# MLP weight pieces of 1 MB fetched two to a DMA into neighbouring slots of the ring

## The edit

w_up and w_down are laid out in HBM so that two consecutive pieces stand side by side: 128 rows of 16 KB. One DMA brings both into two neighbouring slots and raises the semaphore of the first of them; both pieces wait for that one. The ring for these is ten pairs of slots in the order of `TWO_SLOTS` (20 slots; slot 14 holds only the w_out piece n = 14). The w_out pieces stay single; n = 15, which went to slot 0, now goes to slot 17. The first four twos (n = 16 to 23) are issued ahead of the load of `xr`, where single pieces up to n = 24 were before.

```diff
--- before.py
+++ after.py
@@ -115,7 +115,8 @@
 MIXED_EARLY = APAIRS + CPAIRS
 MIXED_AFTER = (3, 5, 7, 9, 11, 12, 13, 14, 16)
 FIRST_SLOTS = (0, 11, 12, 13, *range(1, 11), RING2)
-SLOTS_IN_TURN = (*FIRST_SLOTS[:MIXED_EARLY], *range(RING2 + 1, RING2 + FREED_EARLY), *FIRST_SLOTS[MIXED_EARLY:], *range(RING2 + FREED_EARLY, SLOTS2))
+LAST_OUT_SLOT = RING2 + FREED_EARLY - 1
+TWO_SLOTS = ((12, 13), (0, 1), (2, 3), (4, 5), (15, 16), (6, 7), (8, 9), (10, 11), (17, 18), (19, 20))
 PIECE2 = 2048
 
 
@@ -137,12 +138,19 @@
 
 def slot2(n):
 
-    return FIRST_SLOTS[n] if n < len(FIRST_SLOTS) else SLOTS_IN_TURN[(n - len(FIRST_SLOTS)) % SLOTS2]
+    if n < KT:
+        return FIRST_SLOTS[n] if n < len(FIRST_SLOTS) else LAST_OUT_SLOT
+    return TWO_SLOTS[(n - KT) // 2 % len(TWO_SLOTS)][n % 2]
+
+
+def signal2(n):
+
+    return slot2(n) if n < KT else slot2(n - n % 2)
 
 
 def turn2(n):
 
-    return sum(1 for m in range(n) if slot2(m) == slot2(n))
+    return sum(1 for m in range(n - n % 2 if n >= KT else n) if signal2(m) == signal2(n) and (m < KT or m % 2 == 0))
 
 
 def before(n, slot_of):
@@ -477,7 +485,8 @@
         U = f2(D // 2)
         H = f2(KT * T).rearrange("p (b i h t) -> p b i h t", b=2, i=4, h=2)
         rectified_s, hid = (row_turning, aside[:, PIECE2:PIECE2 + 512]), (aside[:, PIECE2 + 512:PIECE2 + 1024], f2(512))
-        raw2 += [f2(PIECE2) for _ in range(FREED_EARLY - 1 + FREED_LATE)]
+        more2 = f2((FREED_EARLY - 1 + FREED_LATE) * PIECE2)
+        raw2 += [more2[:, PIECE2 * b:PIECE2 * b + PIECE2] for b in range(FREED_EARLY - 1 + FREED_LATE)]
         st2, mv2, both2, dev2, var2, rs2 = f2(12), f2(2), f2(2), f2(1), f2(1), f2(1)
         hscl, hshf = f2(KT), f2(KT)
         second.close()
@@ -562,9 +571,13 @@
             else:
                 eng.wait_ge(rawld[slot1(n)], 16 * turn1(n) + 16)
 
+        def two_slots(slot):
+            base, at = (ring2, slot) if slot < RING2 else (more2, slot - RING2 - 1)
+            return base[:, PIECE2 * at:PIECE2 * at + 2 * PIECE2]
+
         def wait_piece2(eng, n):
-            rows = ROWS_WHOLE // RINGW if ROWS_FROM <= slot2(n) < ROWS_FROM + RINGW else 0
-            eng.wait_ge(rawld2[slot2(n)], 16 * (rows + turn2(n)) + 16)
+            rows = ROWS_WHOLE // RINGW if ROWS_FROM <= signal2(n) < ROWS_FROM + RINGW else 0
+            eng.wait_ge(rawld2[signal2(n)], 16 * (rows + turn2(n)) + 16)
 
         def length(n):
 
@@ -793,8 +806,7 @@
 
             last = BPAIRS - 1
 
-            def piece2(n):
-                kind, e, x = SECOND[n]
+            def slot_free(n):
                 slot, prior = slot2(n), before(n, slot2)
                 if prior is not None:
                     sp.wait_ge(used2, prior + 1)
@@ -804,12 +816,16 @@
                     ready(sp, ("rc", last), ("tr", last, 2), ("nk", last, 2))
                 elif slot >= RING2 + FREED_EARLY:
                     ready(sp, ("y", last))
-                to = raw2[slot]
-                if kind == "up":
-                    sp.dma_start(to, w_up[e, x]).then_inc(rawld2[slot], 16)
-                else:
-                    row = MIXER_ORDER[x] if kind == "out" else 8 * e + x
-                    sp.dma_start(to, (w_out if kind == "out" else w_down)[row]).then_inc(rawld2[slot], 16)
+
+            def out_piece(n):
+                slot_free(n)
+                sp.dma_start(raw2[slot2(n)], w_out[MIXER_ORDER[n]]).then_inc(rawld2[slot2(n)], 16)
+
+            def two_pieces(n):
+                kind, e, x = SECOND[n]
+                slot_free(n)
+                slot_free(n + 1)
+                sp.dma_start(two_slots(slot2(n)), (w_up if kind == "up" else w_down)[e, x // 2]).then_inc(rawld2[slot2(n)], 16)
 
             for j in range(1, BPAIRS):
                 if j > 3:
@@ -828,18 +844,20 @@
                         scatter(last)
                         features_stored(sp)
                     for n in ((), (), (0,), (1, 2), (3,))[j]:
-                        piece2(n)
+                        out_piece(n)
                 elif j == last:
                     there(sp, ("bk", last - 1, 4))
                     there(sp, ("at", last - 1, 2))
                     ready(sp, ("rr", last - 1, 0))
                     sp.wait_ge(R["rows"], ROWS_WHOLE)
                     for n in range(4, RING2):
-                        piece2(n)
+                        out_piece(n)
             load_late(last)
 
-            for n in range(RING2, RING2 + 1 + MIXED_EARLY):
-                piece2(n)
+            for n in range(RING2, KT):
+                out_piece(n)
+            for n in range(KT, KT + 8, 2):
+                two_pieces(n)
             ready(sp, ("inv", last, 2), ("gk", last, 2), ("rr", last, 0))
             there(sp, ("at", last, 2))
             there(sp, ("bk", last, 4))
@@ -847,8 +865,8 @@
             there(sp, ("zz", last, 2))
             there(sp, ("w", last, 2))
             sp.dma_start(lncol, small_lncol).then_inc(E["columns"], 16)
-            for n in range(RING2 + 1 + MIXED_EARLY, N2):
-                piece2(n)
+            for n in range(KT + 8, N2, 2):
+                two_pieces(n)
             for b in range(2):
                 sp.wait_ge(E["final"], b + 1)
                 sp.dma_start(out[:, 512 * b:512 * b + 512], xr[:, 512 * b:512 * b + 512]).then_inc(E["stored"], 16)
@@ -2380,8 +2398,8 @@
         wvu=np.stack([moving(cols(4, 512)), moving(cols(0, 512))]),
         wrg=wide(np.concatenate([cols(b0, 6 * P), cols(b0 + 20, P)], 1), RGW),
         w_out=a["w_out"][0].reshape(KT, P, D),
-        w_up=a["w_up"][0].reshape(8, 2, P, EFF, 1024).transpose(3, 0, 2, 1, 4).reshape(EFF, 8, P, PIECE2),
-        w_down=a["w_down"][0].reshape(DFF // P, P, D),
+        w_up=a["w_up"][0].reshape(4, 4, P, EFF, 1024).transpose(3, 0, 2, 1, 4).reshape(EFF, 4, P, 2 * PIECE2),
+        w_down=a["w_down"][0].reshape(EFF, 4, 2, P, D).transpose(0, 1, 3, 2, 4).reshape(EFF, 4, P, 2 * PIECE2),
         small_both=np.concatenate([np.eye(P), head, strict], 1),
         small_masks=masks,
         small_lncol=np.concatenate([by_column(a[n][0], KT) for n in ("ln1_g", "ln1_b", "ln2_g", "ln2_b")], 1),
```

## What the kernel has to compute

```python
        mix_l = jnp.matmul(jnp.concatenate([ya_l, yb_l, yc_l], axis=-1), w_out[l])
        xl = layer_norm(ALPHA * xl + g1 * mix_l, ln1_g[l], ln1_b[l])
        xl = layer_norm(ALPHA * xl + g2 * sq_relu_mlp(xl * (1.0 + sc2) + sh2, w_up[l], w_down[l]),
                        ln2_g[l], ln2_b[l])
```

## The kernel as it stood

| | |
|---|---|
| time, median of 3 (lowest to highest) | 1486.21 us (1479.73 to 1490.47) |
| span of the profiled execution (the times above are those of the runs; no separate one is given for it) | 1477.3 us, core 7; all cores 1453.7 to 1477.3 |
| TensorE matmul busy | 1235.0 us (84%) |
| VectorE, ScalarE, GpSimd busy | 591.4 (40%), 291.8 (20%), 364.7 us (25%) |
| moved by DMA | 357.51 MB, mean 242 GB/s |
| w_up, w_down, w_out pieces | 64, 64 and 16 DMAs of 1024.0 KB; median 32.6, 32.9, 24.1 us from issue to landing |
| chain that ended last, whole span | PE 39%, DMA 32%, POOL 15% |

### One profiled run, no edit

One profiled execution on the slowest core, in us unless ns is written; L12 is line 12 of the kernel. 1 busy time (PEld: TensorE's weight loads), 2 busy tenths in 40 slices (PEclk: granted clock), 3 DMA queues, 4 the chain that ended last, 5 costly groups with the idle time before them and its releaser, 6 DMA issues.

```text
span 1477.3 us, 25416 instructions; the slowest of 8 cores (1453.7 to 1477.3 us)
## 1 busy us (share of the span) xinstructions
PE 1235.0 (84%) x10946; PEld 849.5 (58%) x10946; DVE 591.4 (40%) x1042; ACT 291.8 (20%) x540; POOL 364.7 (25%) x436
## 2 busy tenths in 40 slices
PE   3677699999978999999997798789977987776765
PEld 0245489999758988887886676667542332221211
DVE  0222277765356446877689533443332000000002
ACT  0112201111350142243325133133110000000000
POOL 1000053343005202968758558000000000000000
PEclk9978989999998999999998889899987999999998
DMA  9998699876673214432624878889999999999996
GB/s 285 321 310 271 224 274 272 256 208 193 205 220 99 66 44 139 131 114 71 198 104 141 259 208 284 246 287 293 332 337 342 340 336 343 339 340 342 334 343 230
DMA packets 103814, 357.51 MB, mean 242 GB/s; under 512 B 42680, under 2 KB 46288, under 8 KB 75544
## 3 DMA queue, kind: packets, MB, share of 16 engines
q1 hardware_dynamic: 87528, 296.95, 62.0%
q10 hardware_dynamic: 16176, 58.95, 12.9%
HBM read 333.80 MB, written 22.05 MB: 241 GB/s over the span
## 4 chain that ended last, share of the span: by engine, by line
PE 39%; DMA 32%; POOL 15%; SPq 7%; DVE 3%; issue 3%; ACT 1%; ACTq 0%; POOLq 0%; DVEq 0%
DMA buf<-w_up 9%; DMA buf<-w_down 9%; POOL buf L888 7%; PE bank L1306 7%; PE bank L916 7%; POOL buf L887 7%; PE bank L917 7%; PE bank L918 7%; DMA buf<-ada 7%; DMA buf<-diagonal_blocks 2%; SPq L736 2%; DMA turned_inverse_blocks<-buf 2%; PE bank L1023 1%; SPq L733 1%; PE bank L1144 1%
## 5 line engine op out<-in xcount | busy, mean ns | idle before, releaser
L1306 PE MATMUL bank<-buf 128*64 128x512 f32 x1152 | 278.0, 612 | 86.7 <-DMA buf<-w_down 43.9
L916 PE MATMUL bank<-buf 128*128 128x330 f32 (+1 forms) x832 | 296.1, 356 | 10.5 <-POOL buf L867 4.6
L917 PE MATMUL bank<-buf 128*128 128x330 f32 (+1 forms) x832 | 289.5, 348 | 0.0
L918 PE MATMUL bank<-buf 128*128 128x330 f32 (+1 forms) x832 | 289.3, 348 | 0.0
L1306 PEld LDWEIGHTS bank<-buf 128*64 128x64 f32 x1152 | 76.9, 139 | 263.3 <-issue 110.0
L916 PEld LDWEIGHTS bank<-buf 128*128 128x128 f32 x832 | 160.8, 193 | 33.3 <-issue 11.5
L918 PEld LDWEIGHTS bank<-buf 128*128 128x128 f32 x832 | 160.5, 193 | 9.1
L917 PEld LDWEIGHTS bank<-buf 128*128 128x128 f32 x832 | 161.0, 193 | 7.6
L865 POOL CAST buf<-buf 128x1024 fp32r<-128x1024 f32 x30 | 34.9, 1163 | 375.3 <-DMA buf<-wst 375.3
L888 POOL TENSOR_TENSOR buf<-buf 68x30 f32<-68x30 f32 (+9 forms) x180 | 118.9, 660 | 14.1
L887 POOL TENSOR_TENSOR buf<-buf 68x30 f32<-68x30 f32 (+9 forms) x180 | 116.2, 645 | 14.1
(11 more groups left out here) (247 smaller groups left out, 1360.2 us busy)
## 6 DMA issues: line engine op xcount, KB each, us to landing
buf<-w_up SPq DMA_DIRECT2D x64, 1024.0 KB, 32.6
buf<-w_down SPq DMA_DIRECT2D x64, 1024.0 KB, 32.9
buf<-ada SPq DMA_DIRECT2D x32, 1024.0 KB, 10.5
buf<-adaquarters SPq DMA_DIRECT2D x32, 1024.0 KB, 18.0
buf<-adarows ACTq DMA_DIRECT2D x60, 512.0 KB, 6.7
buf<-wst SPq DMA_DIRECT2D x52, 512.0 KB, 5.6
buf<-w_out SPq DMA_DIRECT2D x16, 1024.0 KB, 24.1
buf<-wvu SPq DMA_DIRECT2D x16, 512.0 KB, 6.8
```

Of the source, the lines that this page charges most:

```text
L916: pe.matmul(dst, wh[slot][:, c], high, start=k == 0, stop=False)
L917: pe.matmul(dst, wh[slot][:, c], rest, start=False, stop=False)
L918: mm = pe.matmul(dst, wl[slot][:, c], high, start=False, stop=k == KT - 1)
L1306: mm = pe.matmul(dst[hs, :], lhs, piece[:, columns(b, h)], start=first, stop=last_one)
```

## On the chip

Change in run time: +1.9%.

| | before | after |
|---|---|---|
| time, median (lowest to highest) of 4 runs each | 1486.78 us (1479.73 to 1490.47) | 1514.39 us (1511.22 to 1517.11) |
| ratio, 95% interval | | 1.0193 (1.0154 to 1.0231) |
| profiled execution: span of its slowest core | 1477.3 us (core 7) | 1510.2 us (core 2); the execution's time 1512.25 us |
| span of core 7 | 1477.3 us | 1505.1 us |
| w_up and w_down DMAs | 128 of 1024.0 KB, 32.6 and 32.9 us to landing | 64 of 2048.0 KB, 55.9 and 56.8 us |

The kernel is 27.6 us slower. The two profiles are compared on core 7, which is the core shown before the prediction and lies near the slowest in both.

The account below looks back on a forecast made before the run. The prediction took the DMA engines to bound the kernel from about 1025 us to the last piece: 1486 + 26 (idle DMA) + 2 (extra matmuls at the end) = 1514 us. It predicted 1513 us, range 1502 to 1522.

Parts of the forecast that it names:

- The DMA engines bound the end, so that idle time there comes back in full.: From about 1025 to 1465 us: DMA engines 0.97 to 0.98 busy, bytes unchanged, so idle time returns in full.
- the hole is 26 us: SyncE's queue: n = 15 waits for the `rc` copy, nothing of the MLP issued before 1085.8 us; about 26 us idle.
- The pieces under way would be done at the usual rate, at about 1061 us.: Eleven w_out pieces n = 4 to 14, 11.5 MB issued from 1025.3 us, done about 1061 us at 321 to 339 GB/s.
- Two pieces land together at the end, 2 us more.: At the kernel's end: both last pieces land together, leaving TensorE sixteen matmuls instead of eight, 2 us more.
- `xr` and the columns land near 1117 us, and the DMA bound hides their delay.: At the MLP's start: `xr` and columns land behind nine pieces, near 1117 us, a few us late, hidden by DMA.
- Rows of 16 KB could raise the rate; 1 to 2% was called likelier than 7%.: Over 134 MB: 7% faster, 366 for 339 GB/s, takes 28 us back, leaving 1486 us; likelier 1 to 2%, 4 to 8 us.

Follow-up runs that it names:

- the kernel with the hole alone: Kernel before, single 1 MB pieces; only w_out piece n = 15 moved from slot 0 to 17, others shifting slots: ratio 1.0195, median 1505.84 us against 1479.09.

## Review

### Why the prediction was right, and where it was off

The prediction was 1513 us with a range of 1502 to 1522; measured were 1514.39 us against 1486.78 before. The main cause of the slowdown is that the DMA engines, which bound the kernel from about 1025 us to its end, stand nearly idle for some 30 us (6 GB/s on average from 1058 to 1088 us on core 7), because a weight piece whose slot comes free late was put ahead of all others in the in-order queue. Against the kernel before, 9.5 MB fewer moved between 1050 and 1100 us, which is 28 us at 340 GB/s. With that slot assignment alone, in a kernel of single 1 MB pieces, the ratio was 1.0195 (1.0175 to 1.0216); with all the pairing and a slot that is free early it was 1.0024 (0.9995 to 1.0054). The granted TensorE clock of the last stretch fell with the pairing, from 0.99 to 0.91 on core 7, and not with the loss: it was 0.99 in the first of these two kernels and 0.91 in the second.

- *The DMA engines bound the end, so that idle time there comes back in full.* Right. After the change their share from 1200 to 1450 us is 1.00 at 338 GB/s on core 7, and the last weights arrive 26.0 us later.
- *The last w_out piece (n = 15) moves from slot 0 to slot 17, waits for the copy of `rc` (the receptance tile of the last pair of heads), and holds back everything behind it; the hole is 26 us.* Right in mechanism and size. The queue stood at that piece until 1087 us, 1 us longer than said, as `rc` itself was copied at 1086.57 us and not at 1085.50. The core's missing 9.5 MB between 1050 and 1100 us are 28.0 us; 1.4 us of them it had gained just ahead, at 381 GB/s in place of 332 from 1040 to 1050 us. Issuing the same piece, with the same late slot, behind the first four double DMAs left a ratio of 1.0050 (1.0003 to 1.0096), so it is the place in the queue that costs, not the late slot.
- *The pieces under way would be done at the usual rate, at about 1061 us.* The hole opened at about 1058 us: core 7 moved 352 GB/s on average from 1025 to 1058 us, and up to 381, where the forecast took 321 to 339. So the hole was some 4 us longer than forecast, and the bytes that went out faster ahead of it took most of that back. The 26.0 us by which the last weights came later meet the forecast's 26 in part because these two errors cancel.
- *Two pieces land together at the end, 2 us more.* Right: 3.68 us of matmuls behind the last landing in place of 1.96. The times are too coarse to show it.
- *`xr` and the columns land near 1117 us, and the DMA bound hides their delay.* `xr` landed at 1120 us (issued 1090.58, 29.6 us), 3 us later than said, and the MLP's input was 7 us late. That this costs nothing was not shown as well as the rest: with those loads ahead of the hole the ratio was 1.0171 (1.0130 to 1.0212) against 1.0193 for the whole change, which leaves room for a few us.
- *Rows of 16 KB could raise the rate; 1 to 2% was called likelier than 7%.* This step missed. On core 7 the rate was 338 GB/s after against 340 before, 1200 to 1450 us. Among kernels measured together later, the one with single pieces and the hole had 339 to 340 GB/s on all eight cores, mean 339.4; the double DMAs with `xr` ahead of the hole had 341 to 343, mean 342.1. That is 0.8%, 3 us of the 395 us that 134 MB take. (The 366 GB/s of the forecast are 8% above 339 and not 7, and 134 MB would gain 29 us by it and not 28.) The forecast's 1513 us rested little on it.

The Trainium skill, DMA: Bandwidth & Descriptors, Rules for kernel authors, asks for at least 1 MiB per DMA for the highest bandwidth. The traces agree: the kernel before was at that size already, and doubling it brought at most 0.8% here.

### What to carry to other kernels

In an in-order DMA queue, what a transfer waits for belongs to every transfer behind it. When slots are reassigned, list for each issue the event that frees its slot, in queue order, and check that no late event stands ahead of an early one; here the slot of one piece out of 144 cost 28 us while the 64 merged DMAs cost 0 to 8. Here merging DMAs had little to win: the DMA engines were busy at a share of 1.00 with single pieces already (1200 to 1450 us), so the issues saved were none that they had waited for.

### What the runs showed of the hardware

A core whose neighbour has nothing in flight gets more bandwidth than the 340 GB/s that all cores show together. In the kernel with the hole alone, cores 6 and 7 had their holes at different times. While core 6 stood idle from 1060 to 1070 us, core 7 moved 406 GB/s (its window is shown above); while core 7 stood idle from 1090 to 1100 us, core 6 moved 402. Core 6:

```profile
1060.00:1070.00 10.00, 10.00 (x170) 5.91 (x168) 0.76 (x2) 1.39 (x3) 0.00 (x0) 1.00 0.05 19
...
1090.00:1100.00 10.00, 8.62 (x74) 3.78 (x71) 3.99 (x15) 1.17 (x2) 0.00 (x0) 1.00 0.96 402
```

From 1090 to 1100 us the other six cores, whose neighbours were all streaming, moved 318 to 333, so it is the neighbour that counts. In both windows the busy share is 0.96 to 0.98, as it is at 340 GB/s: the share says that transfers are under way, not how fast. The same shows on cores 3 (420 GB/s beside 2 on core 2) and 5 (423 beside 11 on core 4) from 1070 to 1080 us. In the changed kernel core 7 moved 381 GB/s from 1040 to 1050 us while core 6 moved 82. The Trainium skill, HBM Reference, Specifications (TRN2), has two cores share an HBM domain, with about 358 GB/s each when both stream and about 425 for one alone; the traces agree in kind, with 340, which is 5% lower, and 402 to 423. For a hole this means that its cost should depend a little on whether the neighbour's falls at the same time. That is an estimate and no run varied it: 66 GB/s more for 10 us are 0.66 MB, or 2 us at 340 GB/s.

Landing weights by twos also lowered the granted TensorE clock. From 1200 to 1450 us it was 0.98 to 1.00 on all cores of the kernel before and of the one with the hole alone, and 0.82 to 0.93 on all cores of the four kernels with double DMAs. After the change TensorE waits for these weights about half as often and longer. One row of core 7 before and one after (start us, us, what; in brackets the wait ahead of it):

```profile
1306.00 1.94 PE L1306 MATMUL bank<-buf 128*64 128x512 f32 x8 [1.53 <-DMA buf<-w_up]
...
1307.96 3.65 PE L1324 MATMUL bank<-buf 128*64 128x512 f32 x16 [2.64 <-DMA buf<-w_down]
```

That the longer waits are what lowers the clock is not shown; no run separates them from the rest of the pairing. Here the lower clock cost at most the 0 to 8 us of the double DMAs without the hole, as TensorE had time to spare behind the DMA engines.
